# Experts: bias rows on 64 partitions, sigmoid read from the PSUM banks, and one weight piece in 24 on GpSimd

### What does this kernel compute?

```python
def expert_block(args):
    xb, e = args
    hid = xb @ w_mlp1[e] + b_mlp1[e]
    glu = jnp.minimum(hid[..., ::2], SWIGLU_LIMIT)
    lin = jnp.clip(hid[..., 1::2], -SWIGLU_LIMIT, SWIGLU_LIMIT)
    act = glu * jax.nn.sigmoid(SWIGLU_ALPHA * glu) * (lin + 1.0)
    return act @ w_mlp2[e] + b_mlp2[e]
```

### What was edited?

The bias matrix is loaded as four groups of 32 partitions instead of one: groups 0 and 1 hold one half of its columns, groups 2 and 3 the other, and the second group of each pair is turned into the low part. One matmul over 64 partitions then adds the high and the low part of a bank's bias. The "+1" of the linear half is added to the bias once, and its clip becomes -6 to 8. The sigmoid reads the unclipped values from PSUM on ScalarE; the product of value and sigmoid is made by VectorE from PSUM and clipped afterwards, at the value that it has at 7. The selecting row is written by ScalarE instead of VectorE. GpSimd makes the low part of the fourth piece of each second matrix. Gathers are started an expert earlier in program order.

```diff
+POOL_PIECE = 11
+GLU_MOST = float(7.0 / (1.0 + np.exp(-1.702 * 7.0)))
...
-            sp.wait_ge(*self.low(e * PER_EXPERT + (c - E_RAW + 1)))
+            self.wait_low(sp, (e, c - E_RAW))
...
+    def on_pool(self, piece):
+        return (piece[1] - POOL_PIECE) % PER_EXPERT == 0
+
+    def wait_low(self, eng, piece):
+
+        e, c = piece
+        by_pool = (c - POOL_PIECE) // PER_EXPERT + 1
+        if self.on_pool(piece):
+            eng.wait_ge(*self.low_pool(e + by_pool))
+        else:
+            eng.wait_ge(*self.low(e * (PER_EXPERT - 1) + (c + 1 - by_pool)))
+
     def split_low(self, dve, piece):
+        if not self.on_pool(piece):
+            self.subtract_high(dve, piece, self.low)
+
+    def split_low_pool(self, pool, piece):
+        self.subtract_high(pool, piece, self.low_pool)
+
+    def subtract_high(self, eng, piece, done):
         e, c = piece
-        dve.wait_ge(*self.high(e * PER_EXPERT + (c + 1)))
+        eng.wait_ge(*self.high(e * PER_EXPERT + (c + 1)))
         if not isinstance(e, int) or PER_EXPERT * e + c >= E_PARTS:
-            dve.wait_ge(*self.used(e * PER_EXPERT + (c - E_PARTS + 1)))
-        self.core.nc.vector.tensor_tensor(self.lo[:, c % E_PARTS, :], self.raw[:, c % E_RAW, :], self.hi[:, c % E_PARTS, :], ALU.subtract).then_inc(self.low.sem, 1)
+            eng.wait_ge(*self.used(e * PER_EXPERT + (c - E_PARTS + 1)))
+        eng.tensor_tensor(self.lo[:, c % E_PARTS, :], self.raw[:, c % E_RAW, :], self.hi[:, c % E_PARTS, :], ALU.subtract).then_inc(done.sem, 1)
 
...
-        b1 = [sb(n, [E, 2 * F], F32R) for n in ("b1_high", "b1_low")]
-        hid, sg, act_sb, y = sb("hidden", [P, 2, F]), sb("sigmoid", [P, F]), sb("act", [P, F]), sb("y", [P, D])
-        idx, chosen = [sb(f"index_now{q}", [P, 1], I32) for q in range(2)], sb("expert_row", [E, P], F32R)
-        glu, lin = hid[:, 0, :], hid[:, 1, :]
-        b1_raw = hid[0:E].rearrange("e two n -> e (two n)")
+        b1 = sb("b1_parts", [P, 2, BANK], F32R)
+        four = sb("ident_four", [P, E])
+        lin, sg, act_sb, y = sb("lin", [P, F]), sb("sigmoid", [P, F]), sb("act", [P, F]), sb("y", [P, D])
+        idx, chosen = [sb(f"index_now{q}", [P, 1], I32) for q in range(2)], sb("expert_row", [P, P], F32R)
+        b1_raw = sb("b1_raw", [P, 2, BANK])
         banks = core.psum
         pair = banks[:, 0:4, :].rearrange("p b n -> p (b n)").rearrange("p (n two) -> p two n", two=2)
         turned_banks = banks[:, 4:6, :].rearrange("p b (k n) -> p (b k) n", n=P)
...
-                sp.dma_start(b1_raw, W["b_mlp1"][0]).then_inc(b1_full.sem, 16)
+                for g in range(4):
+                    rows = slice(g * E, (g + 1) * E)
+                    sp.dma_start(b1_raw[rows], W["b_mlp1"][0].rearrange("e (i two n) -> e i two n", two=2, n=BANK)[:, :, g // 2, :]).then_inc(b1_full.sem, 16)
+                    sp.dma_start(four[rows], W["ident"][0:E, 0:E]).then_inc(b1_full.sem, 16)
...
+                def body(e, q, ahead=True):
+                    moe.split_low_pool(pool, moe.second_piece(e - 1, POOL_PIECE - W2_PIECES))
+                    if ahead:
+                        gather(e + 2, q, True)
+
                 gather(0, 0, False)
                 gather(1, 1, False)
-                with pool.Fori(1, E // 2) as i:
-                    gather(2 * i, 0, True)
-                    gather(2 * i + 1, 1, True)
+                moe.split_low_pool(pool, moe.first_piece(0, POOL_PIECE))
+                gather(2, 0, True)
+                body(1, 1)
+                with pool.Fori(1, (E - 2) // 2) as i:
+                    body(2 * i, 0)
+                    body(2 * i + 1, 1)
+                body(E - 2, 0, False)
+                body(E - 1, 1, False)
...
                 def hidden(e, first):
                     pe.wait_ge(*expert_chosen(e + 1))
                     if not first:
-                        pe.wait_ge(*hidden_taken(e))
+                        pe.wait_ge(*glu_taken(e))
+                        pe.wait_ge(*lin_taken(e))
                     for n in range(4):
-                        cols = slice(n * BANK, (n + 1) * BANK)
-                        nc.tensor.matmul(banks[:, n, :], chosen[:], b1[0][:, cols], start=True, stop=False)
-                        nc.tensor.matmul(banks[:, n, :], chosen[:], b1[1][:, cols], start=False, stop=False)
+                        rows = slice(n % 2 * 2 * E, (n % 2 + 1) * 2 * E)
+                        nc.tensor.matmul(banks[:, n, :], chosen[rows], b1[rows, n // 2, :], start=True, stop=False)
...
-                        pe.wait_ge(*moe.low(moe.through(piece)))
+                        moe.wait_low(pe, piece)
...
             def _(act):
-                def copy_x(e, hidden_done):
+                def choose(e):
+                    nc.scalar.activation(chosen[:], four[:, bass.ds(e, 1)].broadcast_to([P, P]), ACT.Copy).then_inc(expert_chosen.sem, 1)
+
+                def copy_x(e):
                     act.wait_ge(*x_turned(e + 1))
-                    if hidden_done is not None:
-                        act.wait_ge(*moe.used(hidden_done))
                     nc.scalar.activation(xT[0][:], turned_banks, ACT.Copy).then_inc(xT_high.sem, 1)
...
+                    act.wait_ge(*moe.used(hidden_done))
+                    if output:
+                        act.wait_ge(*act_ready(e))
+                    nc.scalar.activation(sg[:], pair[:, 0, :], ACT.Sigmoid, scale=1.702).then_inc(sigmoid_ready.sem, 1)
                     if not last:
-                        copy_x(e + 1, hidden_done)
-                    act.wait_ge(*glu_ready(e + 1))
-                    nc.scalar.activation(sg[:], glu, ACT.Sigmoid, scale=1.702).then_inc(sigmoid_ready.sem, 1)
+                        copy_x(e + 1)
+                        choose(e + 1)
                     for k in range(E_PARTS):
                         moe.split_high(act, (e + 1, k - W2_PIECES))
                     act.wait_ge(*act_turned(e + 1))
...
-                act.wait_ge(*b1_full(16))
-                nc.scalar.activation(b1[0][:], b1_raw, ACT.Copy).then_inc(b1_high.sem, 1)
-                copy_x(0, None)
+                act.wait_ge(*b1_open(1))
+                nc.scalar.activation(b1[:], b1_raw[:], ACT.Copy).then_inc(b1_high.sem, 1)
+                choose(0)
+                copy_x(0)
...
-                def index(e, q, h, reused):
-                    if reused:
+                def index(e, q, h=None):
+                    if h is not None:
                         dve.wait_ge(*gathered[q](16 * h))
                     nc.vector.tensor_scalar(idx[q][:], moe.index[:, bass.ds(e * BLOCKS, 1)], 0, None, ALU.add).then_inc(index_ready.sem, 1)
-
-                def choose(e):
-                    nc.vector.tensor_scalar(chosen[:], core.ident[0:E, bass.ds(e, 1)].broadcast_to([E, P]), 0.0, None, ALU.add).then_inc(expert_chosen.sem, 1)
 
                 def low_x(e):
                     dve.wait_ge(*xT_high(e + 1))
                     nc.vector.tensor_tensor(xT[1][:], turned_banks, xT[0][:], ALU.subtract).then_inc(xT_low.sem, 1)
 
-                def body(e, q, h, last=False, output=True):
-                    if not last and output:
-                        index(e + 1, 1 - q, h + (1 if q else 0), True)
+                def body(e, q, h, last=False, output=True, ahead=True):
                     for k in range(W1_PIECES - E_PARTS, W1_PIECES):
                         moe.split_low(dve, moe.first_piece(e, k))
                     for k in range(W2_PIECES if output else 0):
                         moe.split_low(dve, moe.second_piece(e - 1, k))
-                    dve.wait_ge(*moe.used(moe.through(moe.first_piece(e, last_first))))
-                    nc.vector.tensor_scalar(glu, pair[:, 0, :], 7.0, None, ALU.min).then_inc(glu_ready.sem, 1)
-                    nc.vector.tensor_scalar(lin, pair[:, 1, :], 7.0, -7.0, ALU.min, ALU.max).then_inc(hidden_taken.sem, 1)
+                    moe.split_low(dve, (e + 1, -W2_PIECES))
+                    dve.wait_ge(*sigmoid_ready(e + 1))
+                    if output:
+                        dve.wait_ge(*act_ready(e))
+                    nc.vector.tensor_scalar(lin[:], pair[:, 1, :], 8.0, -6.0, ALU.min, ALU.max).then_inc(lin_taken.sem, 1)
+                    if output:
+                        dve.wait_ge(*act_turned(e))
+                    nc.vector.tensor_tensor(act_sb[:], pair[:, 0, :], sg[:], ALU.mult).then_inc(glu_taken.sem, 1)
                     if not last:
                         low_x(e + 1)
-                        choose(e + 1)
-                    for k in range(2):
-                        moe.split_low(dve, (e + 1, k - W2_PIECES))
-                    dve.wait_ge(*hidden_taken(e + 1))
-                    dve.wait_ge(*glu_ready(e + 1))
-                    if output:
-                        dve.wait_ge(*act_turned(e))
-                    nc.vector.scalar_tensor_tensor(out=act_sb[:], in0=lin, scalar=1.0, in1=glu, op0=ALU.add, op1=ALU.mult).then_inc(pre_act.sem, 1)
```

(47 more changed lines are left out.)

### Where does the old version spend its time?

One profiled execution on the slowest core, in us unless ns is written; L12 is line 12 of the kernel. 1 busy time (PEld: TensorE's weight loads), 2 busy tenths in 40 slices (PEclk: granted clock), 3 DMA queues, 4 the chain that ended last, 5 costly groups with the idle time before them and its releaser, 6 DMA issues. The chain is left out here.

```text
span 3381.2 us, 41649 instructions
## 1 busy us (share of the span) xinstructions
PE 2986.6 (88%) x13705; PEld 2358.4 (70%) x13705; DVE 2264.6 (67%) x3153; ACT 1614.3 (48%) x2067; POOL 171.0 (5%) x98
## 2 busy tenths in 40 slices
PE   7767796389999999999999359889999998899998
PEld 5544565378888888888888247557888775578887
DVE  6546744389999999999999446455444555654444
ACT  5322332167777777777777132433222324432332
POOL 0000000201001000100100200000000000000000
PEclk9876658589999999999999669899999999999999
DMA  9300000379999999999999332113333321132332
GB/s 356 116 18 0 4 1 3 119 279 376 373 372 360 375 373 356 376 376 367 363 375 341 117 116 69 32 44 118 94 99 95 105 75 51 51 100 81 100 100 87
DMA packets 263300, 610.07 MB, mean 180 GB/s; under 512 B 21116, under 2 KB 113036, under 8 KB 263144
## 3 DMA queue, kind: packets, MB, share of 16 engines
q1 hardware_dynamic: 245712, 549.31, 44.9%
q0 software_dynamic: 10816, 37.11, 3.0%
q10 hardware_dynamic: 6648, 22.00, 1.6%
HBM read 583.10 MB, written 25.24 MB: 180 GB/s over the span
## 5 line engine op out<-in xcount | busy, mean ns | idle before, releaser
L1179 DVE TENSOR_TENSOR weights_low<-pieces,weights_high 128x1024 fp32r<-128x1024 f32 x768 | 914.7, 1216 | 56.0 <-ACT weights_high L1172 17.1
L1172 ACT ACTIVATE weights_high<-pieces 128x1024 fp32r<-128x1024 f32 x768 | 796.1, 1058 | 206.1 <-PE banks L373 203.6
L371 PE MATMUL banks<-weights_high,xT_high 128*128 128x512 f32 x1024 | 403.9, 394 | 0.0
L373 PE MATMUL banks<-weights_high,xT_low 128*128 128x512 f32 x1024 | 400.3, 391 | 0.0
L372 PE MATMUL banks<-weights_low,xT_high 128*128 128x512 f32 x1024 | 400.2, 391 | 0.0
L1875 ACT ACTIVATE weights_high<-pieces 128x1024 fp32r<-128x1024 f32 x192 | 201.0, 1054 | 358.9 <-DMA pieces<-in_w_up 257.9
L1879 DVE TENSOR_TENSOR weights_low<-pieces,weights_high 128x1024 fp32r<-128x1024 f32 x192 | 233.8, 1223 | 128.9 <-ACT weights_high L1875 127.5
L371 PE MATMUL banks<-hT_high,weights_high 128*128 128x512 f32 x704 | 282.9, 402 | 2.8 <-DVE hT_low L2808 2.8
L372 PE MATMUL banks<-hT_low,weights_high 128*128 128x512 f32 x704 | 275.3, 391 | 0.0
L373 PE MATMUL banks<-hT_high,weights_low 128*128 128x512 f32 x704 | 275.0, 391 | 0.0
L371 PEld LDWEIGHTS banks<-weights_high,xT_high 128*128 128x128 f32 x1024 | 193.2, 189 | 51.5 <-issue 12.2
(11 more groups left out here) (410 smaller groups left out, 4964.8 us busy)
## 6 DMA issues: line engine op xcount, KB each, us to landing
pieces<-in_w_mlp SPq DMA_DIRECT2D x768, 512.0 KB, 7.7
pieces<-in_w_up SPq DMA_DIRECT2D x64, 512.0 KB, 4.1
pieces<-in_w_down SPq DMA_DIRECT2D x64, 512.0 KB, 3.5
pieces<-in_w_in SPq DMA_DIRECT2D x56, 512.0 KB, 5.0
pieces<-in_w_ada SPq DMA_DIRECT2D x48, 512.0 KB, 8.8
expert_out<-y ACTq DMA_DIRECT2D x32, 512.0 KB, 7.2
pieces<-in_w_out SPq DMA_DIRECT2D x16, 512.0 KB, 4.4
pieces<-in_w_o SPq DMA_DIRECT2D x8, 512.0 KB, 5.2
```

The source lines that it names most:

```text
L371: nc.tensor.matmul(out, a[0], b[0], start=start, stop=False)
L373: return nc.tensor.matmul(out, a[1], b[0], start=False, stop=stop)
L1172: self.core.nc.scalar.activation(self.hi[:, c % E_PARTS, :], self.raw[:, c % E_RAW, :], ACT.Copy).then_inc(self.high.sem, 1)
L1179: self.core.nc.vector.tensor_tensor(self.lo[:, c % E_PARTS, :], self.raw[:, c % E_RAW, :], self.hi[:, c % E_PARTS, :], ALU.subtract).then_ ...
```

### What were the times without the change?

| what | value |
| --- | --- |
| time, median of 3 (lowest to highest) | 3383.8 us (3382.62 to 3386.22) |
| the profiled execution's own time | 3383.07 us |
| span of its trace | 3381.2 us |
| TensorE matmul busy | 2986.6 us, 88% |
| VectorE busy | 2264.6 us, 67% |
| ScalarE busy | 1614.3 us, 48% |
| GpSimd busy | 171.0 us, 5% |
| bias matmuls of the experts: first and last start | 674.6 and 1827.3 us |
| transfers from 900 to 1700 us: mean; lowest and highest of 20 us slices | 369 GB/s; 328 and 414 GB/s |

### Did it help?

Change in run time: -1.4%.

| | us |
| --- | --- |
| before, median of 4 (lowest to highest) | 3385.01 (3382.62 to 3389.31) |
| after, median of 4 (lowest to highest) | 3337.58 (3333.89 to 3342.95) |
| after, the profiled execution's own time; span of its trace | 3333.89; 3331.7 |

The kernel is faster: after over before is 0.986, 95% interval 0.9843 to 0.9877.

A forecast was written before the change was run, and what follows sets the result against it. The prediction took TensorE to bound the expert stage, with VectorE (95% busy) and transfers close behind. From 3383.8 us it took 29 and about 1 us for waits, and stated 3356 us, range 3347 to 3376.

The forecast's parts named there:

- TensorE sets the pace: Expert stage: TensorE is busy all of the stretches from 900 to 1700 us; ScalarE's weight copies wait for its buffers, not transfers.
- 380 were forecast: Expert stage transfers: they must rise from about 370 to 380 GB/s, taken as possible since slices show over 400.
- Four matmuls fewer at 0.23 us, 0.9 us per expert: TensorE's bias step: four matmuls instead of eight, starts 0.23 us apart, take 0.9 us from each of 32 experts, 29 us.
- About 1 us for waits removed: Last term of the sum: removed waits take about 1 us more from the whole time.
- the tight place: Activation: before, its last VectorE multiply ends at 1013.11 us and TensorE's transposes start at 1013.24 us.
- as early as before: Activation after: VectorE waits for ScalarE's weight copy until 1005.7; six operations at 1.13 us then end at about 1012.7 us.
- three fewer: VectorE, per expert: three operations fewer take nothing from the end themselves, but keep VectorE from becoming the limit.
- GpSimd's subtract has time enough: GpSimd's low part: the subtract has seven pieces of time, some 9 us, ahead of its use.
- Setup within a few us: Before the experts: the setup of the biases stays within a few us.

### Why the prediction had the sign and cause right and the size wrong

The main cause of the measured 47.4 us (3385.01 to 3337.58) is TensorE's bias step, the time from an expert's first bias matmul to its first product: it fell from 2.05 to 0.67 us in each of 32 experts, 44 us in all. With the old bias put back and all else kept, the kernel took 3377.87 us, only 6 us below the kernel before. But the bias alone does not give that gain: with nothing else changed the kernel took 3363.34 us. The condition is the earlier gather, GpSimd's indirect load of the next experts' rows of x, which is a part of the same change. In what follows, the period is the time from one expert to the next, 36.90 us before and 35.33 us after.

- **"TensorE sets the pace", right.** Between 900 and 1700 us it showed no row of waiting for transfers, before or after, and the period moved with its work. The transfers rose from about 370 to 386 GB/s, where 380 were forecast, without a wait.
- **"Four matmuls fewer at 0.23 us, 0.9 us per expert", the step that failed.** That fewer bias matmuls shorten TensorE's work was right, and the term was mis-sized: it measured 1.38 us. The count was costed at the distance of matmuls that follow each other on the same rows of the array. But the diff alternates between partitions 0 to 63 and 64 to 127, and the two matmuls of such a pair started in the same instant (two at 1038.54, two at 1038.88 us, just before a first product at 1039.21 us). With all four put on partitions 0 to 63 the step was 1.14 us and the kernel took 3352.11 us: the pairs are worth 0.47 us per expert, some 15 us. The Trainium skill says so ("TensorE: Matmul & The Clock Gate", Part 3: Packing small matmuls): small matmuls on distinct row groups run at the same time. The trace agrees, and the diff's `rows = slice(n % 2 * 2 * E, ...)` could have been read that way.
- **"About 1 us for waits removed", too small.** In the kernel before, the last multiply of the activation ended 0.13 us ahead of TensorE's transposes of it, which the prediction had in hand and called the tight place. It put the new end at about 1012.7 us, "as early as before"; that is 0.5 us ahead of the old start of the transposes, and 0.5 us ahead is where the new order ended. So the timing was right, and the wait that goes with it was counted as 1 us in all instead of 0.17 us per expert. With the old bias put back, this part of the change alone took the period from 36.90 to 36.71 us, 0.19 x 32 = 6 us; with the short bias and the early gather but the old activation the kernel took 3346.15 us, about 9 us above the kernel after. There VectorE kept a period of 35.60 us with all of its old operations: that it has three fewer, which the prediction wanted so that it does not become the limit, is worth at most the 0.27 us from there to 35.33.
- **"GpSimd's subtract has time enough", right but for the first expert (1.3 us of waiting), and it gains nothing.** GpSimd took 2.69 us for a piece and stretched a VectorE subtract beside it to about 2.5 us. With every piece on VectorE the kernel took 3334.33 us, the same.
- **"Setup within a few us", right:** TensorE waited 5.4 us, once, for the bias's low parts, and the first activation's high part began 3.5 us later. The terms that the prediction writes out (3383.8 - 29 - 1) give 3354 us; it states 3356 and gives the setup no number.
- **What the prediction did not mention: the gather.** The change writes the row index of an expert an expert earlier in program order, so that the gather starts 25.4 us ahead of its use instead of 17.4. In the kernel before, it arrived in time. With the bias shortened alone, 11 of 22 experts waited up to 2.2 us for it. Added to the short bias, the earlier gather brought 3363.34 down to 3346.15 us. With the whole change but the GpSimd piece and a late gather, the kernel took 3407.05 us, slower than before. A sum of terms that are each read from the kernel before cannot see this: the wait appears only at the new pace. That it did not spoil the forecast gain was luck, since the prediction did not reckon with the move that prevents it.

Sum: 1.38 us for the bias and 0.17 us at the activation, times 32, are 49.6 us; less 3.5 us at the start they are 46 us, against 47.4 measured. In the first period the kernel after gained 2.0 us more than in the others; why is open.

### What carries over to other kernels?

Matmuls that use half of the partitions are worth putting on different halves and issuing in turn, and then cost as pairs: here four took 0.67 us and not 1.14. When the engine that sets the pace is made faster, look at every transfer that is issued just in time by another engine, and issue it a stage earlier in the same change. Work moved to GpSimd beside VectorE is worth timing by itself: here VectorE lost as much time as it was spared.

### What did the runs show of the hardware?

- A GpSimd instruction that issues an indirect gather took about 1.1 us where it followed the low part of x, and 11.30 us where VectorE started ten subtracts with both inputs in SBUF, 1.13 us apart, without a pause. In the kernel before it took 3.4 and 4.5 us, at the same place in the program, with four subtracts before VectorE's first pause. All 81 gathers of over 3 us, in three kernels, ended between 0.56 us ahead of and 0.81 us after the first VectorE instruction that started late, so the length goes with VectorE's first pause. What holds it there, and that the pause releases it, is not shown: with the short bias, the early gather and the old activation it took 1.13 us beside two such subtracts, in a row of VectorE instructions without a pause.
- GpSimd's first subtract started at 690.23 us within a row of VectorE subtracts and took 9.51 us: VectorE paused at 697.53 us, and it ended at 699.74 us. Later ones, of which the median is 2.69 us, began at or just before a pause of VectorE.
- VectorE's subtract, otherwise 1.22 us, took up to 2.54 us when it started during GpSimd's subtract, and then ended about one subtract's length after GpSimd's; with no subtract on GpSimd none took over 1.23 us. The Trainium skill ("SBUF — State Buffer", Who interferes with whom) says that a VectorE instruction with two SBUF inputs contends with a GpSimd instruction that reads SBUF; this trace agrees. The same section says that a tensor_tensor did not stall transfers that GpSimd issues; the gathers of 11.3 us, which ended with VectorE's pause, speak against that for an indirect one, at that place of the program.
- Two matmuls of 64 rows on different halves of the partitions started in the same instant (both at 1038.54 us); the step of four took 0.67 us instead of the 1.14 us that it took on the same half.
